# Matmul order and slab order in the second block of a two-block transformer kernel

### Which function is being tuned?

```python
proj = rms_norm(x, norm_g) @ w_in           # split: MLA latents and gate, conv h/b/c and gate, SWA q/k/v and gate
q = (rms_norm(q_lat, ..) @ w_qb)            # 8 heads of 96 (64 + 32 with rotary positions)
kv = (rms_norm(kv_lat, ..) @ w_kvb)         # 8 heads of 64 (k) + 64 (v)
y_mla  = softmax(causal(q k^T)) @ v * silu(g_mla)       # q and k normed per head, then rotated
y_conv = c_b * causal_conv3(c_c * c_h) * silu(g_conv)
y_swa  = softmax(window128(q k^T) + alibi, sink) @ v * silu(g_swa)   # 8 heads of 64, 2 kv heads
x = x + concat([y_mla, y_conv, y_swa]) @ w_out
```

### Which lines change?

It acts in six places of the second block.

1. `by_v` and `s_by_v` (the products with V of MLA and SWA): the inner loop is now over the two heads, so consecutive matmuls write partitions 0 to 63 and 64 to 127 of the bank in turn.
2. `s_scores`: the scores of two SWA heads are computed in one call, at every even step, with matmuls that read partitions 0 to 63 and 64 to 127 in turn. It takes four banks at once, where it took two at each step.
3. The fills: the 12 conv slabs come first, the four SWA gate slabs after them. Silu of the SWA gates runs before the first SWA softmax.
4. The gate slabs before the fills are six instead of seven; the seventh runs after the last fill.
5. The squares of MLA q and k have a buffer each, and the square root runs for q and for k by itself.
6. The VectorE splits between the two sums of squares are gone from that place; the same iterator hands them out later.

```diff
-        for name, slabs, units in [... ("gates", 8 - GATES_FIRST, ...), ("fill", ...), ("out1", 8, 8), ("out2", 8, 8)]:
+        GATES_FIRST, GATES_MID = 1, 6
+        for name, slabs, units in [... ("gates", GATES_MID, GATES_MID), ("fill", ...), ("gate_last", 1, 1), ("out1", 8, 8), ("out2", 8, 8)]:
...
-        PM2.take(("s_score", 0), 2)
+        def take_scores(first):
+            for h in (first, first + 1):
+                PM2.take(("s_score", h), 2)
+        take_scores(0)
         PM2.take(("pv", MLA_H // 2 - 1), 1)
         for h in range(SWA_H + 1):
-            if 1 <= h < SWA_H:
-                PM2.take(("s_score", h), 2)
+            if h % 2 == 0 and 2 <= h < SWA_H:
+                take_scores(h)
...
 # ScalarE
-                nc.scalar.activation(sq2, qh..., ACT.Square).then_inc(S("mla_sq"), 1)
-                gates(GATES_FIRST, 1)
...
-                act.wait_ge(S("mla_ssq"), 1)
-                nc.scalar.activation(sq2, kh..., ACT.Square).then_inc(S("mla_sq"), 1)
-                gates(GATES_FIRST + 1, 1)
-                act.wait_ge(S("mla_ssq"), 2)
-                nc.scalar.activation(st2[:, 0:64], st2[:, 0:64], ACT.Sqrt, ...).then_inc(S("mla_rms"), 1)
-                gates(GATES_FIRST + 2, 6 - GATES_FIRST)
+                nc.scalar.activation(mla_sq[0], qh..., ACT.Square).then_inc(S("mla_sq"), 1)
...
+                nc.scalar.activation(mla_sq[1], kh..., ACT.Square).then_inc(S("mla_sq"), 1)
+                for a in range(2):
+                    act.wait_ge(S("mla_ssq"), a + 1)
+                    nc.scalar.activation(st2[:, 32 * a:32 * a + 32], ..., ACT.Sqrt, ...).then_inc(S("mla_rms"), 1)
+                    if a == 0:
+                        gates(GATES_FIRST, 1)
+                gates(GATES_FIRST + 1, GATES_MID - 1)
...
+                gates(7, 1)
                 weights_in(STEPS2 - 2)
                 weights_in(STEPS2 - 1)
+                nc.scalar.activation(y2[:, 4:8, :], y2[:, 4:8, :], ACT.Silu).then_inc(S("swa_gates"), 1)
                 for h in range(SWA_H + 1):
...
-                    if h == 0:
-                        nc.scalar.activation(y2[:, 4:8, :], y2[:, 4:8, :], ACT.Silu).then_inc(S("swa_gates"), 1)
 # VectorE, fills
-                    if g % 4 == 2:
-                        conv_tile(g // 4, 0)
-                    if g % 4 == 3:
-                        conv_tile(g // 4, 1)
-                        conv_tile(g // 4, 2)
-                        dve.wait_ge(S("cv_free"), g // 4 + 1)
-                        y_high(4 + g // 4)
+                    if g % 3 == 2 and g < CONV_FILLS:
+                        conv_tile(g // 3, 0)
+                    if g % 3 == 0 and 3 <= g <= CONV_FILLS:
+                        i = g // 3 - 1
+                        conv_tile(i, 1)
+                        conv_tile(i, 2)
+                        dve.wait_ge(S("cv_free"), i + 1)
+                        y_high(4 + i)
 # TensorE
-                for i in range(GATES_FIRST, 8):
+                for i in range(GATES_FIRST, 7):
                     slab_t(pe, gate_slab(i), gate_unit(i), 0, 0, hh, hl, KD)
...
-                    for a in range(2):
-                        for kt in range(TT):
+                    for kt in range(TT):
+                        for a in range(2):
                             done = nc.tensor.matmul(bank[64 * a:64 * a + 64, kt * P:SEQ], vh[:, kt, 2 * j + a, :], ...)
...
-                def s_scores(h):
-                    r = slice(64 * (h % 2), 64 * (h % 2) + 64)
-                    for a in range(2):
-                        bank = take_pm(pe, PM2[("s_score", h)] + a)
-                        for b in (2 * a, 2 * a + 1):
+                def s_scores(first):
+                    heads = (first, first + 1)
+                    banks = [[take_pm(pe, PM2[("s_score", h)] + a) for a in range(2)] for h in heads]
+                    for b in range(TT):
+                        k0 = max(b - 1, 0)
+                        for h in heads:
+                            r = slice(64 * (h % 2), 64 * (h % 2) + 64)
+                            done = nc.tensor.matmul(banks[h % 2][b // 2][...], qts[r, h // 2, ...], kts[r, h // 4, ...], ...)
...
                     if h == 0:
+                        slab_t(pe, v_gl, n_gl, 0, 0, hh, hl, KD)
                         weights_t(STEPS2 - 2)
                         weights_t(STEPS2 - 1)
...
-                    if h < SWA_H:
+                    if h < SWA_H and h % 2 == 0:
                         s_scores(h)
```

More of the change, by code:

```diff
@@ L377, in program @@
         sq2 = at(19456, 3072)
+        mla_sq = [sq2, at(11264, 3072)]
         st2 = rinv[:, :]
@@ L398, in program @@
                                                (parts_at("y2_hi_swa", 11264, 4), 4)) for i in range(n)]
-        Y_ORDER = [4, 5, 6, 0, 1, 2, 7, 3, 8, 9, 10, 11]
+        Y_ORDER = [4, 5, 6, 7, 0, 1, 2, 3, 8, 9, 10, 11]
         y2_lo = [y2_parts[:, i, :] for i in (0, 1, 2, 3, 8, 9, 10, 11, 4, 5, 6, 7)]
-        GATES_FIRST = 1
+        GATES_FIRST, GATES_MID = 1, 6
         SL2, UN2, PM2 = Schedule(), Schedule(), Schedule()
-        for name, slabs, units in [("lat", 4, 4), ("swa", 8, 8), ("gates_first", GATES_FIRST, GATES_FIRST), ("heads", 4, 16), ("gates", 8 - GATES_FIRST, 8 - GATES_FIRST), ("fill", MLA_H * TT // 2, MLA_H * TT // 2), ("out1", 8, 8), ("out2", 8, 8)]:
+        for name, slabs, units in [("lat", 4, 4), ("swa", 8, 8), ("gates_first", GATES_FIRST, GATES_FIRST), ("heads", 4, 16), ("gates", GATES_MID, GATES_MID), ("fill", MLA_H * TT // 2, MLA_H * TT // 2), ("gate_last", 1, 1), ("out1", 8, 8), ("out2", 8, 8)]:
             SL2.take(name, slabs)
@@ L440, in program @@
         v_g1, n_g1 = SL2["gates_first"], UN2["gates_first"]
+        v_gl, n_gl = SL2["gate_last"], UN2["gate_last"]
         SL2_END = SL2.total
+        CONV_FILLS = 12
         def gate_slab(i):
-            return v_g1 + i if i < GATES_FIRST else v_gt + i - GATES_FIRST
+            return v_g1 + i if i < GATES_FIRST else v_gt + i - GATES_FIRST if i < 7 else v_gl
         def gate_unit(i):
-            return n_g1 + i if i < GATES_FIRST else n_gt + i - GATES_FIRST
+            return n_g1 + i if i < GATES_FIRST else n_gt + i - GATES_FIRST if i < 7 else n_gl
         HEADS_KN = [(2, 512), (2, 256), (1, 512), (1, 512)]
@@ L1057, in _ @@
                     hi_ahead2(v_hd + j)
+                for i in range(4):
+                    unit_left(act, n_hd + 4 + i)
+                nc.scalar.activation(mla_sq[0], qh.rearrange("p t h d -> p (t h d)"), ACT.Square).then_inc(S("mla_sq"), 1)
                 nc.scalar.activation(kh[:, :, :, MLA_NOPE:MLA_QK], lat[:, :, LAT - MLA_ROPE:LAT].unsqueeze(2).broadcast_to([P, TT, MLA_H, MLA_ROPE]), ACT.Copy)\
                     .then_inc(S("kh_ready"), 1)
-                for i in range(4):
-                    unit_left(act, n_hd + 4 + i)
-                nc.scalar.activation(sq2, qh.rearrange("p t h d -> p (t h d)"), ACT.Square).then_inc(S("mla_sq"), 1)
-                gates(GATES_FIRST, 1)
                 act.wait_ge(S("kh_ready"), 1)
@@ L1068, in _ @@
                     unit_left(act, n_hd + 8 + i)
-                act.wait_ge(S("mla_ssq"), 1)
-                nc.scalar.activation(sq2, kh.rearrange("p t h d -> p (t h d)"), ACT.Square).then_inc(S("mla_sq"), 1)
-                gates(GATES_FIRST + 1, 1)
-                act.wait_ge(S("mla_ssq"), 2)
-                nc.scalar.activation(st2[:, 0:64], st2[:, 0:64], ACT.Sqrt, bias=eps[:, :], scale=1.0 / MLA_QK).then_inc(S("mla_rms"), 1)
-                gates(GATES_FIRST + 2, 6 - GATES_FIRST)
+                act.wait_ge(slab_done, v_hd + 4)
+                nc.scalar.activation(mla_sq[1], kh.rearrange("p t h d -> p (t h d)"), ACT.Square).then_inc(S("mla_sq"), 1)
+                for a in range(2):
+                    act.wait_ge(S("mla_ssq"), a + 1)
+                    nc.scalar.activation(st2[:, 32 * a:32 * a + 32], st2[:, 32 * a:32 * a + 32], ACT.Sqrt, bias=eps[:, :], scale=1.0 / MLA_QK)\
+                        .then_inc(S("mla_rms"), 1)
+                    if a == 0:
+                        gates(GATES_FIRST, 1)
+                gates(GATES_FIRST + 1, GATES_MID - 1)
                 def heads_in(h):
@@ L1112, in _ @@
                                 nc.scalar.activation(kts[:, i - 4, :], pm_filled(act, u), ACT.Copy).then_inc(pm_free[u % 4], 1)
[L1113 to L1116, removed]
+                    if g % 3 == 0 or g >= CONV_FILLS:
+                        if 3 <= g < CONV_FILLS:
+                            unit_left(act, n_fill + g - 1)
+                        dst = cv_h if g < CONV_FILLS else y2[:, 4 + g - CONV_FILLS, :]
                         nc.scalar.activation(dst, unit_filled(act, v_fill + g, n_fill + g), ACT.Copy).then_inc(bank_free[(n_fill + g) % BANKS], 1)
@@ L1131, in _ @@
                         nc.scalar.activation(st2[:, 64:104], st2[:, 64:104], ACT.Sqrt, bias=eps[:, :], scale=1.0 / SWA_D).then_inc(S("swa_rms"), 1)
+                gates(7, 1)
```

(46 more changed lines are left out.)

### What did one profiled run look like?

The page is one execution under the profiler, slowest core; times in us unless marked ns, Lnnn a source line. Parts: engine busy times, 40 slices in busy tenths (PEclk is TensorE's granted clock), DMA queues, the critical chain, the costliest instruction groups (busy, mean ns, idle before and its releaser), DMA issues.

```text
span 2766.6 us, 34151 instructions
## 1 busy us (share of the span) xinstructions
PE 2654.5 (96%) x12228; PEld 2139.0 (77%) x12228; DVE 1623.9 (59%) x2491; ACT 1139.6 (41%) x1963; POOL 233.7 (8%) x186
## 2 busy tenths in 40 slices
PE   6999999999999979999999999999899999899998
PEld 5888787778888868887877788888788767787767
DVE  4735767456776236447675467773327665456674
ACT  3543244434333225442453434332245453355453
POOL 1001201010111010012010101110100010100010
PEclk8999999999999989999999999999999999999999
DMA  7664253523333366552535233333233211332211
GB/s 107 100 81 71 63 86 75 61 84 92 98 92 94 99 81 97 89 75 57 87 78 65 72 89 99 98 91 98 76 96 90 69 46 43 78 103 69 77 39 61
DMA packets 417911, 222.94 MB, mean 81 GB/s; under 512 B 52848, under 2 KB 400880, under 8 KB 417520
## 3 DMA queue, kind: packets, MB, share of 16 engines
q1 hardware_dynamic: 417776, 221.18, 37.4%
HBM read 219.05 MB, written 2.10 MB: 80 GB/s over the span
## 4 chain that ended last, share of the span: by engine, by line
PE 84%; DVE 5%; issue 4%; ACT 3%; DMA 2%; SPq 2%; POOL 1%; POOLq 0%; DVEq 0%; ACTq 0%
PE pg L518 24%; PE pg L520 24%; PE pg L519 24%; PE pm L593 3%; DMA w_raw<-in_w_in_dram 2%; PE pm L2076 1%; ACT w_hi L504 1%; PE pm L2050 1%; SPq L2169 1%; PE pm L1870 1%; PE pm L1963 1%; PE pm L2088 1%; PE pm L1918 1%; DVE w_lo L513 1%; PE pm L2114 1%
## 5 line engine op out<-in xcount | busy, mean ns | idle before, releaser
L513 DVE TENSOR_TENSOR w_lo<-w_raw,w_hi 128x1024 fp32r<-128x1024 f32 (+2 forms) x442 | 536.6, 1216 | 603.0 <-ACT w_hi L504 582.5
L518 PE MATMUL pg<-h_hi,w_hi 128*128 128x512 f32 x1744 | 697.6, 400 | 16.7 <-DVE w_lo L513 9.7
L504 ACT ACTIVATE w_hi<-w_raw 128x1024 fp32r<-128x1024 f32 (+2 forms) x442 | 436.2, 989 | 671.7 <-DMA w_raw<-in_w_in_dram 301.8
L520 PE MATMUL pg<-h_hi,w_lo 128*128 128x512 f32 x1744 | 684.5, 392 | 0.0
L519 PE MATMUL pg<-h_lo,w_hi 128*128 128x512 f32 x1744 | 683.7, 392 | 0.0
L518 PEld LDWEIGHTS pg<-h_hi,w_hi 128*128 128x128 f32 x1744 | 330.9, 190 | 88.8 <-DVE w_lo L513 12.9
L520 PEld LDWEIGHTS pg<-h_hi,w_lo 128*128 128x128 f32 x1744 | 330.0, 189 | 70.5
L519 PEld LDWEIGHTS pg<-h_lo,w_hi 128*128 128x128 f32 x1744 | 331.3, 190 | 64.3
L518 PE MATMUL pg<-w_hi,h_hi 128*128 128x512 f32 (+2 forms) x576 | 222.0, 385 | 9.4 <-POOL h_lo L497 8.6
L519 PE MATMUL pg<-w_lo,h_hi 128*128 128x512 f32 (+2 forms) x576 | 216.4, 376 | 0.0
L520 PE MATMUL pg<-w_hi,h_lo 128*128 128x512 f32 (+2 forms) x576 | 216.4, 376 | 0.0
(11 more groups left out here) (346 smaller groups left out, 3793.9 us busy)
## 6 DMA issues: line engine op xcount, KB each, us to landing
w_raw<-in_w_in_dram SPq DMA_DIRECT2D x186, 512.0 KB, 4.8
w_raw<-in_ffn_w_up_dram SPq DMA_DIRECT2D x88, 512.0 KB, 3.8
w_raw<-in_w_out_dram SPq DMA_DIRECT2D x32, 512.0 KB, 4.1
w_raw<-in_ffn_w_down_dram SPq DMA_DIRECT2D x32, 512.0 KB, 4.1
w_raw<-in_w_branch_b_dram SPq DMA_DIRECT2D x16, 512.0 KB, 4.2
w_raw<-in_ffn_w_down_dram SPq DMA_DIRECT2D x16, 384.0 KB, 3.4
w_raw<-in_w_branch_a_dram SPq DMA_DIRECT2D x16, 256.0 KB, 2.7
w_raw<-in_w_branch_c_dram SPq DMA_DIRECT2D x16, 256.0 KB, 2.7
```

Source lines behind the costliest of these rows:

```text
L504: nc.scalar.activation(w_hi[:, s % HI, 0:n], w_raw[:, s % RAW, 0:n], ACT.Copy).then_inc(hi_done, 1)
L513: nc.vector.tensor_tensor(w_lo[:, s % RAW, 0:n], w_raw[:, s % RAW, 0:n], w_hi[:, s % HI, 0:n].bitcast(F32), ALU.subtract)\
L518: nc.tensor.matmul(dst, l_hi, r_hi, start=start, stop=False)
L520: return nc.tensor.matmul(dst, l_lo, r_hi, start=False, stop=stop)
```

### How long did it take before?

| | before |
|---|---|
| median of 3 runs | 2761.18 us (2759.61 to 2765.76) |
| profiled execution, its own time | 2768.69 us |
| its span | 2766.6 us |
| TensorE matmul busy | 2654.5 us, 96% |
| TensorE weight load busy | 2139.0 us, 77% |
| VectorE busy | 1623.9 us, 59% |
| ScalarE busy | 1139.6 us, 41% |
| GpSimd busy | 233.7 us, 8% |
| chain that ended last | TensorE 84%, VectorE 5%, issue 4%, ScalarE 3%, DMA 2% |
| mean granted TensorE clock | 0.975 of full |

### Did it help?

Change in run time: -1.2%.

The changed kernel takes 2730.82 us (median of 4 runs, 2728.03 to 2733.81), the kernel before 2762.97 us (2759.61 to 2765.76). The ratio is 0.9884, 95% interval 0.9866 to 0.9903: 32 us faster. The profiled executions have spans of 2731.4 and 2766.6 us, 35.2 us apart.

The account below looks back on a forecast made before the run. The prediction took TensorE to bound both layers of the second block: 2761 - 29 (alternating halves) - 10 (moved gate slab) + 10 (bank waits) = about 2732 us, range 2712 to 2750.

Parts of the forecast that it names:

- TensorE bounds these stages: Second block, both layers: TensorE busy 46.86 of 47 us in the SWA steps, so TensorE time removed mostly reaches the end.
- Halves overlap, also halves by output columns: SWA scores and both products with V, second block: at 1.10 ns a column, about 29 us off over two layers.
- the doubt about the output halves: Both products with V: no row shows overlap for halves by output columns, which carry 16 of the 29 us.
- The moved slab fills the hole after the last fill: Gate slab fills 1.70 us idle; idle and lost clock some 8 us a layer, 5 counted won, 10 for both.
- Four banks at once cost waits: Paired SWA scores at steps 0, 2, 4, 6 wait for ScalarE's copies: about 1.2 us each, 10 in all.
- The rotation comes in time: Before the fills: squares and rotations have one gate slab less in front, taken as just enough; no time charged.

### Why the prediction held, and which of its steps did not

**Main cause.** The 32 us come from two parts of about equal size. The slab order by itself (with the early Silu and the split squares and roots, which were not tried apart) made the kernel 0.65% faster (2750.85 against 2768.62 us, 18 us). The alternating products with V by themselves made it 0.67% faster (2750.66 against 2768.62 us). Both together gave 1.4% (2726.28 against 2764.12 us, 38 us), so they add up. The third part, SWA scores in alternating pairs that take four banks at once, brought nothing: with it, the whole change gives 1.16%.

**TensorE bounds these stages.** This held. With only the products alternating, 18.5 us of TensorE time went from the fills and the SWA steps, and these became 18.5 us shorter. In the whole change, 35.8 us of shorter routines and 20.0 us of slab order stand against 35.5 us by which the second block's stages became shorter in the profiled executions (705.3 to 669.8 us). The missing 20.3 us were given back on TensorE itself, as idle time and lost clock.

**Halves overlap, also halves by output columns.** The prediction took 1.10 ns a column from a score pair of the first block and got 29 us, with doubt about the output halves. The overlap is there and the size was too small: two heads' scores went from 3.56 to 1.79 us (1.99 times), the MLA product from 3.93 to 2.37 us (1.66 times), the SWA product from 2.89 to 1.75 us (1.65 times), 35.8 us in all. That is 0.93 to 1.00 ns a column; the row with 1.10 was a call of only two matmuls. The products gain less than the scores because they overlapped in part already. In the kernel before, an MLA product that began at 2536.25 has the second head's first 512-column record at 2537.81, beside the first head's 256- and 128-column ones (each head's records begin with two of 512 columns):

```profile
L2050 PE MATMUL pm<-arena x7: 272/379/643, 2537.5 to 2538.3; 128*64 128x256 f32 x2, 128*64 128x512 f32 x2, 128*64 128x128 f32 x2, 128*64 128x384 f32 x1
```

So the doubt about the output halves could have been settled in the trace of before. The Trainium skill, in TensorEngine Tiling (Array Packing), section Theoretical Speedup, gives up to 2 times for a dimension of 64 or less; the traces agree, at 1.65 to 1.99.

**The moved slab fills the hole after the last fill.** The prediction counted 10 us for all holes together. The step was mis-sized by half: the slab order alone shortened the stages by 20.0 us (18 us as timed). The gate slab left the stage before the heads, which became 7.9 us shorter, and the stage that took it in did not grow (39.6 to 38.4 us), because the slab runs where TensorE had idled for 2.2 us and then worked at a lower clock. What the sum left out is a second hole, at the ninth fill of each layer: 2.70 us idle and a product that took 5.57 instead of 3.93 us. With three fills for each conv tile, VectorE's conv work no longer stands ahead of the row maximum that this product hangs on. The fills became 6.9 us shorter, the SWA steps 4.0 us.

**Four banks at once cost waits.** The prediction put 1.2 us on each of four steps, 10 us in all. This term was too small. With the score routine alone put back to two banks a call, the stages were 2.6 us shorter than in the whole change (667.2 against 669.8 us), although the scores then took 8 x 1.77 = 14.2 us more; so taking four banks at once cost 16.8 us. SWA steps 2, 4 and 6 cost less than predicted (0.78 us idle each, 4.7 us in two layers), the step after the last fill much more: idle time of 2.14, 0.76 and 2.66 us, where the same kernel with two banks a call had 0.42 and 0.94 us; that is 8.4 us in two layers. At that step ScalarE must first leave the moved gate slab, split a weight slab and copy out the last MLA weights, and VectorE must read scores before the product gets a bank. The changed routine also reports both banks of a head together, behind its last matmul; no run parts this from the taking of four banks. The rest is clock. With the slab order alone the first output slab took 5.61 us in both layers. With the products alternating and two banks a call it took 7.20 and 7.21 us, 3.2 us lost. In the whole change it took 7.99 and 7.24 us (a mean granted clock of 0.76 in the latter), and in the first layer the product before it 4.53 instead of 2.37 us and the scores 2.00 instead of 1.79, together 6.4 us lost. These rows give 8.4 + 4.7 + 6.4 = 19.5 of the 20.3 us given back, and 3.2 of them are there without the four banks.

The Trainium skill says on the same page, section PSUM Bottleneck, that tiling speeds up TensorE but not the emptying of PSUM, and that after a speedup of 4 times the copies may become the limit. The trace shows such a case with two halves: TensorE did two heads' scores in 1.79 us and had waited 2.14 us for ScalarE's copies out of banks that they needed.

**The rotation comes in time.** This held, at a small price. Before the MLA heads TensorE waits for two weight splits, 0.63 and 0.49 us in each layer, which it did not do in the kernel before; in the changed order VectorE makes its splits behind the sums of squares.

**The sum.** 2732 us was forecast, 2730.82 measured. The number is good because errors cancelled: the gains were 36 and 20 us instead of 29 and 10, the cost 20 instead of 10, of which 17 for the four banks.

**Open.** Whether the score pairs cost some microseconds or nothing is not settled. In three comparisons of kernels that differ in the score routine alone, the one with pairs is slower each time, but the intervals touch or overlap: 0.9884 with them and 0.986 without in the whole change, 0.9945 and 0.9935 beside head-by-head products, 0.9953 and 0.9933 in the old slab order. Why the clock falls, and on which piece of work, is not shown either. With 1.37 us of idle time and head-by-head products it did not fall in either layer; with the same idle time and alternating products it fell in the output slab of both. Behind the wider holes it fell with either kind of product.

### What carries over to other kernels?

When two small matmuls use 64 of the 128 rows or output columns each, put them next to each other in the order of issue and in different halves; here that took 40 to 50% off their time, with no other change. But count what the pair holds: if both results need their banks at once in a short ring, the next user waits for the slowest reader, and that can eat the whole gain. And look for holes by their cost in clock too: a slab of independent work moved into one came in here almost for nothing, while a periodic side task of VectorE that meets another one in the same step can make a hole of its own.

### What did the runs show of the hardware that was not expected?

Overlap did not need strict alternation. With the scores of two heads one after the other in one call, at full clock, the pair took 2.52 us; two separate calls take 2 x 1.78 = 3.56 us and strict alternation 1.79 us. The gain lies where the two heads meet. In this stretch of the pair that starts at 2650.76:

```profile
L2102 PE MATMUL pm<-arena x4: 373/376/378, 2651.1 to 2651.5; 64*128 64x256 f32 x3, 64*128 64x128 f32 x1
```

The 128-column record is the second head's first, since the first head's own two had run from 2650.76 and 2650.94. It starts at 2651.49, while three records of the first head, issued before it, start only at 2651.70, 2651.92 and 2652.13. So TensorE began the other half's matmuls ahead of their turn in the program, and the two heads ran side by side from there. Within one half, records of 256 columns start 0.21 to 0.22 us apart, as the timeline of the kernel before shows in narrow stretches:

```profile
2679.59 0.59 PE L2088 MATMUL pm<-arena 64*128 64x256 f32 x2
...
2679.80 0.59 PE L2088 MATMUL pm<-arena 64*128 64x256 f32 x2
...
2680.02 0.59 PE L2088 MATMUL pm<-arena 64*128 64x256 f32 x2
```

Where the clock is lost moves, also between the two layers of one kernel. The MLA product after the last fill and the first output slab behind it, first and second layer, in us:

| kernel | product | output slab |
|---|---|---|
| slab order alone | 3.90, 3.90 | 5.61, 5.61 |
| slab order, products alternating | 2.38, 2.37 | 7.20, 7.21 |
| whole change | 4.53, 2.37 | 7.99, 7.24 |
| whole change, products head by head | 6.05, 3.93 | 5.61, 7.19 |
| whole change, products and scores head by head | 5.10, 6.19 | 7.21, 5.62 |
